# Gated attention's decays from one prefix sum a tile, with the blocks' middles subtracted on GpSimd, and three turns of the expert blocks written as plain transposes

### What does this kernel compute?

```python
def log_alpha(lr, direction):
    z = (lr @ gla_w[direction] + gla_b[direction]).astype(f32)
    return split_heads(jax.nn.log_sigmoid(z) / GLA_TAU, GLA_HEADS)
...
o_gl, o_gc = bidirectional_scan(gla_scan, gla_scan,
                                (g_ql, g_kl, g_vl, log_alpha(glr_l, 0)),
                                (g_ql, g_kl, g_vl, log_alpha(glr_l, 1)),
                                (g_qc, g_kc, g_vc, log_alpha(glr_c, 0)),
                                (g_qc, g_kc, g_vc, log_alpha(glr_c, 1)), s0_g)
```

```python
def block_ffn(args):
    b, e = args
    rows = lax.dynamic_slice(row_tok, (b * MOE_BLOCK,), (MOE_BLOCK,))
    xb = t_pad[rows]
    hb = jax.nn.silu(xb @ w_eg[e]) * (xb @ w_eu[e])
    return hb @ w_ed[e]
```

### Which lines change?

The 28 level matrices and their reload in layer 1 go. Each tile gets one inclusive sum in each direction (two products of 128 columns); ScalarE scales them into SBUF. At each of the seven levels GpSimd subtracts each block's middle value (four instructions on half of the elements each), into one of two buffers that ScalarE exponentiates in place. The eighth and ninth step are exponentials of the sums with a factor of +1 or -1 and a bias for each tile. The router's work area gets a buffer of its own. In the expert blocks, three turns that were products with the identity become transposes.

```diff
     c["ones"] = np.ones((P, P), f)
-    lev, masks = [], []
+    masks = []
     for s in LEVELS:
-        blk_t, blk_j = t // (2 * s), j // (2 * s)
-        same = blk_t == blk_j
-        mid = blk_j * 2 * s + s
+        same = t // (2 * s) == j // (2 * s)
         second = (j % (2 * s)) >= s
-        qf = same & second & (t >= mid) & (t <= j)
-        kf = same & ~second & (t > j) & (t < mid)
-        qb = same & ~second & (t >= j) & (t < mid)
-        kb = same & second & (t >= mid) & (t < j)
-        lev += [qf, kf, qb, kb]
         masks.append(same & ((t % (2 * s) >= s) != second))
-    c["levels"] = np.concatenate(lev, 1).astype(f)
     q = np.arange(SEQ)[None, None, :]
...
         glrT = areg[0:LOWRANK + 1, 6144 - TOK:6144]
-        ws_at = COFF["levels"][0]
-        ws = cst[:, ws_at:ws_at + 4096]
+        ws = sb("ws", 3392)
         sm, rsc = ws[:, 0:320], ws[:, 320:1344]
...
         la = tmp[:, 0:1024].rearrange("p (t a) -> p t a", t=TILES)
-        Eb = tmp[:, 1024:2048].rearrange("p (t a) -> p t a", t=TILES)
+        BF, BB = tmp[:, 0:512], tmp[:, 512:1024]
+        Ebuf = [tmp[:, 1024:2048], ws[:, 0:1024]]
         QKb = [tmp[:, 2048 + 1024 * i:3072 + 1024 * i].rearrange("p (a t) -> p a t", a=2) for i in range(2)]
...
-                def decays(v):
-
-                    for p in range(nt // 2):
-                        b = bank_of(pe, ("E", l, v, p))
-                        for i in range(2):
-                            t = 2 * p + i
-                            af, ab = la[:, t, 0:P], la[:, t, P:2 * P]
-                            o = b[:, i * 256:(i + 1) * 256]
-                            if v < len(LEVELS):
-                                mm(o, af, levels[:, v, 0:256], start=True, stop=False)
-                                last = mm(o, ab, levels[:, v, 256:512], start=False, stop=True)
-                            elif i == 0:
-                                mm(o[:, 0:P], ab, const("inc_b"), start=True, stop=True)
-                                last = mm(o[:, P:256], af, const("exc_f"), start=True, stop=True)
-                            else:
-                                mm(o[:, 0:P], af, const("inc_f"), start=True, stop=True)
-                                last = mm(o[:, P:256], ab, const("exc_b"), start=True, stop=True)
-                        done(last, ("E", l, v, p))
-
-                def decays_across():
-
-                    for p in range(2):
-                        b = bank_of(pe, ("E", l, "x", p))
-                        sides = (("inc_f", "inc_b"), ("exc_f", "exc_b"))[p]
-                        for i in range(2):
-                            t = 2 * p + i
-
-                            between = ((None, 1), (0, None))[i] if p == 0 else ((3, None), (None, 2))[i]
-                            for d in range(2):
-                                o = b[:, i * 256 + d * P:i * 256 + (d + 1) * P]
-                                whole = between[d]
-                                last = mm(o, la[:, t, d * P:(d + 1) * P], const(sides[d]), start=True, stop=whole is None)
-                                if whole is not None:
-                                    last = mm(o, la[:, whole, d * P:(d + 1) * P], const("ones"), start=False, stop=True)
-                        done(last, ("E", l, "x", p))
-
-                if l:
-                    pe.wait_ge(sem("levels_again"), 16)
+                for p in range(2):
+                    b = bank_of(pe, ("S", l, p))
+                    for i in range(2):
+                        t = 2 * p + i
+                        mm(b[:, i * P:(i + 1) * P], la[:, t, 0:P], const("inc_f"), start=True, stop=True)
+                        last = mm(b[:, (2 + i) * P:(3 + i) * P], la[:, t, P:2 * P], const("inc_b"), start=True, stop=True)
+                    done(last, ("S", l, p))
                 NL = len(LEVELS) + 1
-                decays(0)
                 for v in range(NL):
-                    if v + 1 < NL:
-                        decays(v + 1)
-                    else:
-                        decays_across()
                     if l == 0:
...
-                    mm(bank[0][:, 0:P], xg[:, :, 0], ident, start=True, stop=True)
-                    for k in range(1, KO):
+                    for k in range(KO):
                         last = tr(bank[k // 4][:, k % 4 * P:(k % 4 + 1) * P], xg[:, :, k], ident)
...
                     for m in range(2):
-                        last = mm(bank[4][:, m * P:(m + 1) * P], hidb[:, m * P:(m + 1) * P], ident, start=True, stop=True)
+                        last = tr(bank[4][:, m * P:(m + 1) * P], hidb[:, m * P:(m + 1) * P], ident)
                     last.then_inc(sem(f"hidT{l}"), 1)
...
                         rows_back(l - 1)
-                        sp.dma_start(ws, consts[:, ws_at:ws_at + 4096]).then_inc(sem("levels_again"), 16)
                     if l == 0 and item == ("in", 0, 0):
...
                     taken(act, ("z", l, t))
-                for v in list(range(NL)) + ["x"]:
-                    n = NL if v == "x" else v
-                    ge(act, sem(f"gla_qk{l}"), n)
-                    for p in range(2 if v == "x" else nt // 2):
-                        key = ("E", l, v, p)
-                        copy(Eb[:, 2 * p:2 * p + 2, :], product(act, key)[:, :].rearrange("p (t a) -> p t a", t=2), key,
-                             1.0 / TAU, ACT.Exp)
+                product(act, ("S", l, 0))
+                product(act, ("S", l, 1))
+                for p in range(2):
+                    key = ("S", l, p)
+                    b = product(act, key)
+                    A(BF[:, p * SEQ:(p + 1) * SEQ], b[:, 0:SEQ], ACT.Copy, scale=1.0 / TAU)
+                    copy(BB[:, p * SEQ:(p + 1) * SEQ], b[:, SEQ:2 * SEQ], key, 1.0 / TAU)
+                taken(act, ("S", l, 0))
+                taken(act, ("S", l, 1))
+
+                def decay(out_, t, forward, sign, whole=None):
+
+                    sums = (BF if forward else BB)[:, t * P:(t + 1) * P]
+                    return A(out_, sums, ACT.Exp, scale=sign, bias=0.0 if whole is None else whole)
+
+                for n in range(NL + 1):
+                    E = Ebuf[n % 2]
+                    if n < len(LEVELS):
+                        act.wait_ge(sem("gla_sub"), len(LEVELS) * l + n + 1)
+                        both = E.rearrange("p (w t) -> p w t", w=2)[:, :, 0:ntok]
+                        last = A(both, both, ACT.Exp)
+                    elif n == len(LEVELS):
+                        ge(act, sem(f"gla_qk{l}"), n - 1)
+                        for t in range(nt):
+                            at, fwd = t * P, t % 2 == 1
+                            decay(E[:, at:at + P], t, fwd, 1.0)
+                            whole = BB[:, t * P:t * P + 1] if fwd else BF[:, t * P + P - 1:t * P + P]
+                            last = decay(E[:, 512 + at:512 + at + P], t, not fwd, -1.0, whole)
+                    else:
+                        ge(act, sem(f"gla_qk{l}"), n - 1)
+                        decay(E[:, 0:P], 0, True, 1.0)
+                        decay(E[:, P:2 * P], 1, True, 1.0, BF[:, P - 1:P])
+                        decay(E[:, 2 * P:3 * P], 0, False, 1.0, BB[:, P:P + 1])
+                        decay(E[:, 3 * P:4 * P], 1, False, 1.0)
+                        decay(E[:, 4 * P:5 * P], 2, True, -1.0, st[:, 380:381])
+                        decay(E[:, 5 * P:6 * P], 3, True, -1.0, BF[:, 4 * P - 1:4 * P])
+                        decay(E[:, 6 * P:7 * P], 2, False, -1.0, BB[:, 2 * P:2 * P + 1])
+                        last = decay(E[:, 7 * P:8 * P], 3, False, -1.0, st[:, 381:382])
+                    last.then_inc(sem("gla_exp"), 1)
                     if l == 0 and n:
...
                     late(act)
-                else:
-                    act.wait_ge(sem("levels_again"), 16)
                 act.wait_ge(sem(f"ret_dist{l}"), 1)
...
-                def tiles_of(a):
-                    return a.rearrange("p (t a) -> p t a", a=P)
-
                 def decayed(v):
-                    for p in range(nt // 2):
-                        taken(dve, ("E", l, v, p))
-                    buf = QKb[v % 2]
-                    TT(tiles_of(buf[:, 0, 0:ntok]), Eb[:, 0:nt, 0:P], tiles_of(qk[:, GQ, 0:ntok]), ALU.mult)
-                    TT(tiles_of(buf[:, 1, 0:ntok]), Eb[:, 0:nt, P:2 * P], tiles_of(qk[:, GK, 0:ntok]), ALU.mult)\
+                    dve.wait_ge(sem("gla_exp"), (NL + 1) * l + v + 1)
+                    buf, E = QKb[v % 2], Ebuf[v % 2]
+                    TT(buf[:, 0, 0:ntok], E[:, 0:ntok], qk[:, GQ, 0:ntok], ALU.mult)
+                    TT(buf[:, 1, 0:ntok], E[:, 512:512 + ntok], qk[:, GK, 0:ntok], ALU.mult)\
                         .then_inc(sem(f"gla_qk{l}"), 1)
                 def decayed_across():
-                    for p in range(2):
-                        taken(dve, ("E", l, "x", p))
-                    buf = QKb[NL % 2]
+                    dve.wait_ge(sem("gla_exp"), (NL + 1) * (l + 1))
```

(27 more changed lines are left out.)

### What does the profiler show before the change?

The page is one execution under the profiler, slowest core; times in us unless marked ns, Lnnn a source line. Parts: engine busy times, 40 slices in busy tenths (PEclk is TensorE's granted clock), DMA queues, the critical chain, the costliest instruction groups (busy, mean ns, idle before and its releaser), DMA issues.

```text
span 2100.6 us, 23415 instructions
## 1 busy us (share of the span) xinstructions
PE 1747.0 (83%) x8324; PEld 882.3 (42%) x8324; DVE 509.6 (24%) x1144; ACT 445.7 (21%) x858; POOL 184.3 (9%) x306
## 2 busy tenths in 40 slices
PE   5999987889989998888786499968897877878883
PEld 2444663446634443333333255544643333334331
DVE  1001355547411110011001701355600001001014
ACT  2311234534111111111111511234211111111111
POOL 0000000000011111111111000000011111111110
PEclk8999998989999999999999699969899999989997
DMA  9212453845299999999987412103689999999963
GB/s 348 111 40 80 169 193 127 316 169 210 80 406 409 369 417 418 381 416 407 417 345 277 193 46 97 60 1 124 245 341 416 413 404 408 402 406 372 411 273 141
DMA packets 144361, 570.22 MB, mean 271 GB/s; under 512 B 25194, under 2 KB 25908, under 8 KB 108724
## 3 DMA queue, kind: packets, MB, share of 16 engines
q1 hardware_dynamic: 121828, 528.55, 63.7%
q0 software_dynamic: 22464, 40.94, 5.2%
q10 hardware_dynamic: 16, 0.00, 0.0%
HBM read 618.65 MB, written 41.99 MB: 314 GB/s over the span
## 4 chain that ended last, share of the span: by engine, by line
PE 56%; DMA 29%; DVE 7%; ACT 3%; issue 3%; SPq 2%; POOLq 0%; DVEq 0%; POOL 0%; ACTq 0%
DMA wreg<-in_w_exp_up 24%; PE bank L901 18%; PE bank L433 8%; PE bank L439 7%; PE bank L922 5%; PE bank L761 4%; DMA wreg<-in_w_mod 2%; SPq L1051 2%; PE bank L409 2%; PE bank L790 1%; DVE areg L1889 1%; PE bank L889 1%; PE bank L534 1%; PE bank L887 1%; DMA qkreg<-in_w_mod 1%
## 5 line engine op out<-in xcount | busy, mean ns | idle before, releaser
L901 PE MATMUL bank<-wreg,hreg 128*64 128x512 f32 x1152 | 289.5, 660 | 83.8 <-DMA wreg<-in_w_exp_up 81.2
L901 PE MATMUL bank<-qkreg,hreg 128*64 128x512 f32 x576 | 257.1, 600 | 32.7 <-issue 32.5
L901 PE MATMUL bank<-vreg,hreg 128*64 128x512 f32 x576 | 257.7, 601 | 0.0
L901 PEld LDWEIGHTS bank<-wreg,hreg 128*64 128x64 f32 x1152 | 95.5, 152 | 274.4 <-issue 274.4
L1844 DVE TENSOR_TENSOR tmp<-tmp,bank 128x256 f32<-128x256 f32 x72 | 30.4, 422 | 659.3 <-ACT tmp L1370 659.3
L433 PE MATMUL bank<-hreg,wreg 128*128 128x512 f32 (+2 forms) x416 | 159.8, 543 | 0.0
L439 PE MATMUL bank<-wreg,hreg 128*128 128x512 f32 (+1 forms) x384 | 157.6, 571 | 2.0 <-ACT hreg L1141 2.0
L901 PEld LDWEIGHTS bank<-qkreg,hreg 128*64 128x64 f32 x576 | 78.0, 138 | 190.3 <-issue 190.2
L1370 ACT ACTIVATE tmp<-bank 128x256 f32<-128x256 f32 x72 | 27.7, 384 | 612.7 <-PE bank L901 612.7
L922 PE MATMUL bank<-wreg,tmp 128*64 128x512 f32 x576 | 131.5, 597 | 24.0 <-issue 22.8
L922 PE MATMUL bank<-qkreg,tmp 128*64 128x512 f32 x288 | 130.3, 595 | 24.3 <-issue 24.3
(11 more groups left out here) (266 smaller groups left out, 2031.9 us busy)
## 6 DMA issues: line engine op xcount, KB each, us to landing
wreg<-in_w_exp_gate SPq DMA_DIRECT2D x72, 1024.0 KB
wreg<-in_w_exp_up SPq DMA_DIRECT2D x72, 1024.0 KB
wreg<-in_w_exp_down SPq DMA_DIRECT2D x72, 1024.0 KB
wreg<-in_w_mod SPq DMA_DIRECT2D x22, 2048.0 KB, 9.3
qkreg<-in_w_exp_gate SPq DMA_DIRECT2D x36, 1024.0 KB
qkreg<-in_w_exp_up SPq DMA_DIRECT2D x36, 1024.0 KB
qkreg<-in_w_exp_down SPq DMA_DIRECT2D x36, 1024.0 KB
vreg<-in_w_exp_gate SPq DMA_DIRECT2D x36, 1024.0 KB
```

The costliest lines, as they stand in the source:

```text
L901: last = mm(bank[2 + h][i * SLOTS:(i + 1) * SLOTS, :].rearrange("p (a n) -> p a n", a=2), xT[:, k, i * SLOTS:(i + 1) * SLOTS], w[i][:, :, ...
```

### How long did it take before?

| What | Before |
|---|---|
| median of three runs | 2096.32 us |
| profiled execution | 2102.62 us, span 2100.6 us |
| TensorE / VectorE / ScalarE / GpSimd busy | 1747.0 / 509.6 / 445.7 / 184.3 us |
| mean granted TensorE clock | 0.93 of full speed |
| gated attention, layer 0 and layer 1 | about 228 to 294 us and 1339.7 to 1370.6 us |
| in a level of layer 0: mod rows, turned rows, scores | 1.92, 1.09, 1.17 us of TensorE |
| in a level of layer 0: two products, four masked copies, one small add | 1.37, 2.56, 0.15 us of VectorE |
| in a level of layer 1: two products, four masked copies | 0.85, 1.43 us of VectorE |
| expert blocks of layer 0 and layer 1 | about 568 to 1137 us and 1526 to 2066 us |
| pieces of the chain in them that wait for expert weights | 23, of 17.4 to 25.4 us each |

### Did it help?

New time over old: 0.997, so close to no change.

The changed kernel takes 2096.59 us (median of 20 runs, 2087.53 to 2108.16) beside 2101.86 us for the kernel before in the same number of runs: ratio 0.997, with a 95% interval of 0.9956 to 0.9985. It is faster by 0.3% (the medians differ by 5.3 us), where 2080 us (range 2066 to 2095) and 0.8% less were forecast. The forecast started from 2096.3 us, a median of three runs, which lay 5.5 us under the 20 runs; that moves its number, but not the change of 16 us that it forecast.

What follows compares the result with a forecast made beforehand. Modulation loads were taken to bound layer 0's gated attention, VectorE layer 1's, and TensorE the expert blocks outside rounds waiting for weights. 2096.3 - 8 (layer 0) + 1 (layer 1) - 9 (expert blocks) = 2080 us, range 2066 to 2095.

Steps and rivals of the forecast that it cites:

- Blocks outside the waiting rounds keep their gain: Expert blocks: plain turns save about 0.3 us a block; some 26 to 30 of 72 blocks give 8 to 9 us.
- A level of layer 0 goes from 7.64 to about 6.7 us: Layer 0's gated attention: each level waits for a 2.1 MB modulation load, 6.9 us at most, so it falls not to 4.
- -8 us for that stage: Layer 0's gated attention: seven shorter levels give 6 to 7 us, the earlier first level 1 or 2 more.
- The earlier first level: Layer 0's gated attention: the first level comes sooner, giving 1 or 2 us.
- VectorE's work in a level: Layer 0's gated attention: two products, four masked copies and one small add keep VectorE 4.3 us a level.
- GpSimd stays below the pace: Gated attention: four subtractions of 256 elements a level take GpSimd 3.4 us in layer 0, about 2 us in layer 1.
- the danger named: Gated attention: short-run subtractions take 2.5 us each, levels 10 us (layer 0), about 5 (layer 1), time about 2120; slower 0.10.
- +1 us for layer 1: Layer 1's gated attention: VectorE keeps 2.3 of 2.65 us a level, so little gain; first level later, last sooner.

### Why was the prediction wrong?

The forecast was 16 us less, -8 in layer 0's gated attention, +1 in layer 1's and -9 in the expert blocks; 5.3 us less were measured. The main cause: the part that was to give half of the gain, the plain turns in the expert blocks, gives next to nothing, because weight loads set the time of the whole expert part and not only of the rounds that were seen to wait. With the loads as they are, the turns alone took the kernel from 2102.26 to 2097.62 us (0.4 to 7.6 us by the interval), and the expert parts of their trace lasted as long as before (552.2 and 525.0 us against 552.2 and 524.0). With half of each expert's weights loaded, the same edit took it from 1914.81 to 1875.87 us, 39 us.

- **Blocks outside the waiting rounds keep their gain (-9 us): wrong, and this is the step that failed.** The forecast took 23 rounds of two blocks as waiting and counted the other 26 blocks as TensorE's alone. The count was close (25 blocks of 13.1 us before, 22 of 12.6 after), and the saving of one was even larger than the 0.3 us forecast, 0.52 us. But the DMA engines were busy all the time from the first block to near the last loads (share 1.00 in both layers, at 405 and 403 GB/s): a TensorE that is early meets the next waiting round early and waits longer there. Four blocks on, a lead of 4.03 us had shrunk to 0.23 us. The total of the loads, and not the products of single rounds, sets the end of the part. Not all of the saving shows as waiting: 72 blocks at 0.52 us are 37 us, and TensorE's busy time in the two parts fell by 22 us (491.9 to 480.9 and 452.1 to 441.1), as the granted clock there went from 0.97 to 0.95 and from 0.95 to 0.93 and the expert products grew longer (means of 600 and 601 ns to 624 and 625).
- **A level of layer 0 goes from 7.64 to about 6.7 us, held by its load and not by an engine: right.** It measured 6.55 us. With half of the load it was 5.3 us, and with three products of constants ahead of each row block, which keep TensorE busy (clock 0.95 in place of 0.74), still 6.3 us. The clock does fall here: the row block from 254.80 us, behind a wait of 1.05 us for its load, took 3.64 us in place of 1.92 at a granted clock of 0.50 (1.2 GHz, the lower of the two levels). The Trainium skill, TensorE: Matmul & The Clock Gate, "Why this matters for your kernels", says that TensorE's rate drops when it idles between bursts; the trace agrees. It changed little here, since the row blocks are 6.3 us apart at a clock of 0.95 and, with the turns put back and no added products, at one of 0.77.
- **-8 us for that stage: too large.** The stage gave 4.6 us in the changed kernel's trace and 6.9 us in the trace of the kernel with the decays alone changed, which has the same instructions there. The earlier first level was sized right: the new start (sums, scaled copies, a table load, subtractions, exponentials) puts the second row block 1.7 us sooner (13.1 us after the input products in place of 14.8), where 1 or 2 were forecast. The levels were not. Seven were counted at 7.64 us, but before the change only four of the seven distances between row blocks were that long; the first was 6.62 and the last two 5.96 and 6.86 us. So from the second to the eighth row block the changed kernel gained 4.1 us (43.4 to 39.3) and not 6 to 7, and it lost 1.1 us behind the eighth (8.5 to 9.7 us until the two streams are paired). VectorE's work in a level, put at 4.3 us, was 4.1 by its own rows (1.37, 2.56 and 0.15); nothing hung on it.
- **GpSimd stays below the pace: right.** A subtraction of 256 elements took 0.61 us alone, where 0.86 was allowed (up to 1.09 while VectorE works beside it), and the danger named, 2.5 us for short runs, did not come: the runs of 1 and 2 elements took what those of 64 took. One began every 0.57 us. The Trainium skill, GPSIMD Engine Reference, "3.1 Elementwise — side-by-side cycle accounting", has about 2.6 cycles an element; at that page's 1.2 GHz that is an estimate of 0.55 us for 256 elements, and the trace agrees.
- **+1 us for layer 1: wrong in sign, small in size.** The stage went from 27.9 to 26.9 us. The later start was as expected (VectorE's first product 8.0 us after the input products in place of 4.6, 3.4 us later), and the end across the tiles came 2.1 us sooner. What was underrated is the levels: they were thought to gain little, as VectorE alone needs 2.3 of 2.65 us, but its instructions start closer together than they last, and without waits a level takes 2.2 us. From the first to the last level that gives 2.3 us.

With the turns' term at nothing, the layer-0 term at -4.6 to -6.9 and layer 1's at -1, the sum is 6 to 8 us, and the timed medians differ by 5.3 us. The medians alone do not show the split: the turns alone measured 4.6 us less and the decays alone 6.7 us less, together more than the whole change; it rests on the stages of the traces. How much of layer 0's gain the next stages hand back is not settled: single traces differ by 1 to 3 us there, in which modulation loads again follow one behind another. Another 3.6 us of the profiled span (the stretch between the two expert parts, 404.6 us before and 401.0 after) are not to be read as a gain of the change, but for layer 1's 1 us: the kernel before with only half of the expert loads has 400.9 us there too, and with only the turns changed 401.1.

### What carries over to other kernels?

Where a part alternates between rounds that wait for loads and rounds that don't, look at the DMA share over the whole part before counting what the unwaiting rounds would save: here, at 0.99 to 1.00, the load total was the time. A cheap way to show it is to halve the loads and make the same edit again. And count what a level gains from several of its rows, the first and last ones too, for the steady ones in the middle flatter the sum.

### What did the runs show that was not expected?

**A plain turn of 128 by 128 float32 is cheaper for TensorE than a product with the identity, by more than the weight loads showed.** Seven plain turns and a product took 1.53 us from the first's start to the last turn's end (689.97 to 691.50), eight plain ones 1.16 us; two hidden turns 0.44 in place of 0.61 us. Together it came to 0.52 us a block, where 0.3 us had been read from the weight loads' rows.

**VectorE's products and GpSimd's subtractions slow each other when both read SBUF.** A level in layer 0 of the changed kernel (timeline):

```profile
240.63 0.69 DVE L1507 TENSOR_TENSOR tmp<-ws,qkreg 128x512 f32<-128x512 f32 x1
...
240.79 1.02 POOL L1899 TENSOR_TENSOR tmp<-tmp 128x256 f32<-128x256 f32 x1 [1.54 <-DVE tmp L1508]
241.24 1.13 DVE L1508 TENSOR_TENSOR tmp<-ws,qkreg 128x512 f32<-128x512 f32 x1
241.79 1.09 POOL L1900 TENSOR_TENSOR tmp<-tmp 128x256 f32<-128x256 f32 x1
...
242.83 0.61 POOL L1901 TENSOR_TENSOR tmp<-tmp 128x256 f32<-128x256 f32 x1
242.88 2.59 DVE L1532 COPY_PREDICATED areg<-mskt,bank 128x512 f32<-128x512 uint8 x4 [0.51 <-PE bank L504]
```

VectorE's product takes 1.13 us in place of 0.69, and GpSimd's subtraction 1.02 to 1.09 in place of 0.61, while they overlap; the masked copies, whose data come from PSUM, keep their 2.6 us beside GpSimd. The Trainium skill, SBUF — State Buffer, "SBUF: two separate sides", says that the two engines share one pair of ports under an exclusive lock, so that one of them blocks for the other's instruction; the trace agrees in these rows. No run takes this away by itself; in layer 0, where the load sets the level, it should cost little.
